# Moving GpSimd's diagonal product to another place in its queue, in a chunked delta-rule operator stage

### What is the reference?

```python
A = jnp.where(strict, jnp.einsum('bhnld,bhnmd->bhnlm', k, k) * decay * beta[..., :, None], 0.0)
rhs = jnp.concatenate([v * beta[..., None], k * (beta * jnp.exp(gc))[..., None]], axis=-1)
sol = lax.linalg.triangular_solve(A + jnp.eye(L, dtype=A.dtype), rhs,
                                  left_side=True, lower=True, unit_diagonal=True)
u, w = sol[..., :Dv], sol[..., Dv:]
...
def step(state, inp):
    u_c, w_c, attn_c, q_c, k_c, d_c = inp
    delta = u_c - jnp.einsum('bhlk,bhkv->bhlv', w_c, state)
    o_c = jnp.einsum('bhlk,bhkv->bhlv', q_c, state) + jnp.einsum('bhlm,bhmv->bhlv', attn_c, delta)
    state = d_c[..., None, None] * state + jnp.einsum('bhlk,bhlv->bhkv', k_c, delta)
    return state, o_c
```

### Which lines change?

`diagonal(1)` moves on GpSimd's queue from behind `mask(1, 4)` to behind `mask(1, 0)` (and behind `chunk_ends(1)` in the `rwc` call), so ahead of `mask(1, 1)`. `diagonal(2)` moves from behind `mask(2, 4)` to the end of turn `i == 1`, behind `mask(2, 0)` (and `chunk_ends(2)`), so ahead of `mask(2, 1)`. `diagonal(0)` stays. The semaphores and the operands are the same.

```diff
                     mask(i, 3)
                     mask(i, 4)
-                    if i:
-                        diagonal(i)
                     if nxt:
                         mask(i + 1, 0)
                         if not delta:
                             chunk_ends(i + 1)
+                        diagonal(i + 1) if i == 0 else None
+                    if i == 1:
+                        diagonal(MIX_T - 1)
```

### What did one profiled run look like?

The page is one execution under the profiler, slowest core; times in us unless marked ns, Lnnn a source line. Parts: engine busy times, 40 slices in busy tenths (PEclk is TensorE's granted clock), DMA queues, the critical chain, the costliest instruction groups (busy, mean ns, idle before and its releaser), DMA issues. The chain is left out here.

```text
span 2358.6 us, 35779 instructions
## 1 busy us (share of the span) xinstructions
PE 2209.3 (94%) x13998; PEld 1744.0 (74%) x13998; DVE 1302.4 (55%) x1703; ACT 913.3 (39%) x1428; POOL 141.5 (6%) x113
## 2 busy tenths in 40 slices
PE   7998999999989999899999999998877689999999
PEld 5786788888866776678888877777857337888887
DVE  4564476663477776376664366783444673533333
ACT  4444432222345555542222355552212443423222
POOL 0000011110000000001110000001322110000000
PEclk9999999999999999999999999999979879999999
DMA  6330333333313220323333323230000002333332
GB/s 224 106 124 19 106 93 99 95 98 98 98 54 112 71 71 26 97 75 104 99 89 100 97 71 96 72 89 20 4 2 3 13 1 73 116 98 95 96 94 71
DMA packets 52583, 186.96 MB, mean 79 GB/s; under 512 B 5712, under 2 KB 5968, under 8 KB 52336
## 3 DMA queue, kind: packets, MB, share of 16 engines
q1 hardware_dynamic: 52176, 184.69, 25.8%
q10 hardware_dynamic: 288, 0.58, 0.1%
HBM read 183.15 MB, written 2.10 MB: 79 GB/s over the span
## 5 line engine op out<-in xcount | busy, mean ns | idle before, releaser
L263 PE MATMUL tail_banks<-tail_r_hi,tail_w_hi 128*128 128x512 f32 x1344 | 529.9, 394 | 7.7 <-DVE tail_r_lo L1648 7.4
L265 PE MATMUL tail_banks<-tail_r_hi,tail_w_lo 128*128 128x512 f32 x1344 | 523.1, 389 | 0.0
L264 PE MATMUL tail_banks<-tail_r_lo,tail_w_hi 128*128 128x512 f32 x1344 | 523.1, 389 | 0.0
L263 PEld LDWEIGHTS tail_banks<-tail_r_hi,tail_w_hi 128*128 128x128 f32 x1344 | 252.3, 188 | 67.9 <-DVE tail_r_lo L1648 7.5
L264 PEld LDWEIGHTS tail_banks<-tail_r_lo,tail_w_hi 128*128 128x128 f32 x1344 | 252.4, 188 | 54.6 <-issue 3.3
L265 PEld LDWEIGHTS tail_banks<-tail_r_hi,tail_w_lo 128*128 128x128 f32 x1344 | 252.3, 188 | 52.9
L248 DVE TENSOR_TENSOR tail_w_lo<-ring,tail_w_hi 128x1024 fp32r<-128x1024 f32 x168 | 241.4, 1439 | 90.1 <-ACT tail_w_hi L242 86.8
L242 ACT ACTIVATE tail_w_hi<-ring 128x1024 fp32r<-128x1024 f32 x168 | 176.6, 1056 | 229.2 <-PE tail_banks L265 226.8
L263 PE MATMUL ff_banks<-ff_r_hi,ff_w_hi 128*128 128x512 f32 x512 | 200.0, 391 | 0.0
L265 PE MATMUL ff_banks<-ff_r_hi,ff_w_lo 128*128 128x512 f32 x512 | 199.2, 389 | 0.0
L264 PE MATMUL ff_banks<-ff_r_lo,ff_w_hi 128*128 128x512 f32 x512 | 199.2, 389 | 0.0
(11 more groups left out here) (476 smaller groups left out, 3565.5 us busy)
## 6 DMA issues: line engine op xcount, KB each, us to landing
ring<-weights SPq DMA_DIRECT2D x315, 512.0 KB, 3.6
na_bias<-window_bias SPq DMA_DIRECT2D x16, 512.0 KB, 5.6
da_rel<-t_rel SPq DMA_DIRECT2D x8, 448.0 KB, 4.4
X<-xT SPq DMA_DIRECT2D x1, 2048.0 KB, 8.9
outT<-X SPq DMA_DIRECT2D x8, 256.0 KB, 2.1
const<-consts SPq DMA_DIRECT2D x1, 1328.5 KB, 14.4
tail_pt<-pT SPq DMA_DIRECT2D x2, 512.0 KB, 3.6
H<-lora ACTq DMA_DIRECT2D x1, 384.0 KB, 3.0
```

Source lines behind the costliest of these rows:

```text
L263: pe.matmul(psum, hi, self.r_hi[:, rhs_slot, :], start=start, stop=False)
L264: pe.matmul(psum, hi, self.r_lo[:, rhs_slot, :], start=False, stop=False)
L265: return pe.matmul(psum, lo, self.r_hi[:, rhs_slot, :], start=False, stop=stop)
```

### What were the times without the change?

| what | value |
|---|---|
| median of 3 runs | 2357.94 us (2357.62 to 2360.4) |
| profiled execution, its own time | 2360.4 us |
| span of the profile | 2358.6 us, 35779 instructions |
| TensorE matmul (PE) busy | 2209.3 us (94%) |
| VectorE (DVE) busy | 1302.4 us (55%) |
| ScalarE (ACT) busy | 913.3 us (39%) |
| GpSimd (POOL) busy | 141.5 us (6%) |
| granted TensorE clock, mean | 0.975 |
| diagonal products of `rwc` (L2522) | 3, first at 1626.0, last at 1698.2 us, 1050 ns |
| diagonal products of `gdc` (L2522) | 3, first at 1734.4, last at 1811.0 us, 1047 ns |
| masks (L2545) | 30, from 1622.1 to 1809.7 us, 1267 ns |

### What happened to the run time?

Slower: a run takes 0.69% more time than it did.

The changed kernel took 2375.36 us (median of 4 runs, 2374.49 to 2376.17) against 2357.78 us before (median of 4 runs, one more than in the table above, 2357.23 to 2360.4): 17.6 us slower by the medians, ratio 1.0069, 95% interval 1.0058 to 1.0082. The spans of the two profiled executions are 2373.2 and 2358.6 us, 14.6 us apart.

A forecast was written before the change was run, and what follows sets the result against it. The prediction took TensorE to set the pace in one serial chain per tile. Four waits of 3.2 us make 12.9, less about 1.9 for a gap, plus 0.5 for clock: +11.5 us, so 2369.5 us, range 2365 to 2374.

The forecast's parts named there:

- The old place cost nothing: GpSimd behind the last masks: a diagonal product ends 1.59 us before the next mask, so taking it away gains 0.
- A wait of 3.9 us, four times, less 0.7 us that was idle anyway: TensorE's XT step behind mask(i, 1), tiles 1 and 2, both calls: 3.2 us net each, 12.9 us in all.
- Issue gaps hidden in the waits: TensorE behind one of the delayed steps: a 1.87 us gap may be hidden in the new wait, taking off about 1.9.
- Clock lost to the idle time: TensorE, from the added idle time: lost clock may add about 0.5 us.
- The strongest rival: Behind the late masks: several issue gaps absorbed, each wait costs about 1 us, time 2362, within 0.2%; chance of same 0.06.

### Why the prediction had the direction and the mechanism right and the size wrong

**The main cause of the measured loss** is a wait at the head of GpSimd's in-order queue. `mt` is the matrix that VectorE writes for each tile, and `di` its diagonal, which GpSimd's product makes. The product waits until the `mt` of the tile before is written, because `di` is one buffer. At the new place it stands ahead of a mask that TensorE needs earlier than `mt` is done, and the mask waits with it. TensorE, which waited for no mask at that step before, stood 3.8 to 3.9 us four times, in tiles 1 and 2 of both calls (`rwc` first, then `gdc`). With a second buffer for `di` and the products at the same new places the kernel took 2362.43 us against 2360.86 for the kernel before, ratio 1.0005 (0.9993 to 1.0017), so the loss goes with the wait. With the wait alone and the products at their old places it took 2370.73 us, ratio 1.0039 (1.0022 to 1.0056). The Trainium skill, page "TensorE: Matmul & The Clock Gate", in the section "Architectural detail: the array is 16× 32×32, not 1× 128×128", says that GpSimd's cores take their queue in strict order. The trace agrees: the mask's own release, TensorE's step of the level before, had come by 1773.5 us, when ScalarE copied its result, and the mask still started at 1780.43 us, behind the product of 1779.42.

**The old place cost nothing: right.** The prediction read that the product ran in idle time of GpSimd, 1.59 us before the next mask. After the change that idle time is 2.60 us, and the mask still starts when TensorE is through its last level.

**A wait of 3.9 us, four times, less 0.7 us that was idle anyway: right.** Predicted was 4 x 3.2 = 12.9 us. Between the two traces TensorE's step starts later by 3.94, 3.93, 3.96 and 3.95 us than the step before it explains, and the wait of about 0.7 us behind each is gone: 15.8 - 2.9 = 12.9 us. With the products moved in the first call only, so two waits of four, 7.0 us were lost.

**Issue gaps hidden in the waits: right in kind, too small.** An issue gap is idle time of TensorE in which the profile shows nothing that it waited for. The prediction took off 1.9 us for one gap. The trace shows three of TensorE's gaps gone, of 1.7, 0.8 and 0.7 us, and one new one of 0.2: 3.0 us.

**Clock lost to the idle time, put at 0.5 us: this is the step that failed.** Its size was guessed, with no row under it. It is measured in the four stretches from the mask that opens tile 1 or 2 to the mask that opens the next tile (in tile 2, to its last mask). They grew by 13.5 us, and 12.9 - 3.0 is 9.9, so 3.6 us are left, seven times the guess. A second reading does not need the other terms: TensorE's busy time in these stretches, for the same instructions, grew by 1.12, 1.48, 0.08 and 1.41 us, which is 4.1 us. So the clock's part is about 4 us, with some tenths open. The granted clock right behind the four waits, in the changed kernel:

```profile
1663.70:1668.10 4.40, 4.35 (x158) 4.36 (x162) 0.00 (x0) 0.60 (x1) 1.28 (x1) 0.61 0.01 4
1693.40:1697.90 4.50, 4.41 (x162) 4.41 (x164) 0.00 (x0) 0.60 (x1) 1.31 (x2) 0.62 0.01 4
1781.70:1786.80 5.10, 5.06 (x152) 5.06 (x154) 0.69 (x1) 1.68 (x3) 1.27 (x1) 0.67 0.01 3
1814.20:1817.60 3.40, 3.32 (x98) 3.32 (x100) 0.00 (x0) 0.60 (x1) 1.28 (x2) 0.54 0.02 5
```

In the kernel before, the same steps, and then the two slow places that it has itself in `gdc`:

```profile
1658.35:1663.90 5.55, 3.28 (x170) 3.03 (x166) 1.31 (x3) 0.60 (x1) 1.27 (x1) 1.00 0.01 3
1685.50:1689.00 3.50, 2.96 (x168) 2.85 (x163) 1.29 (x3) 0.60 (x1) 1.27 (x1) 1.00 0.00 0
1771.35:1774.00 2.65, 2.08 (x110) 1.97 (x103) 1.32 (x3) 0.60 (x1) 1.28 (x1) 1.00 0.00 0
1799.07:1801.70 2.63, 2.06 (x107) 1.95 (x102) 1.31 (x3) 0.60 (x1) 1.27 (x1) 1.00 0.00 0
...
1764.20:1768.50 4.30, 4.23 (x63) 4.26 (x65) 0.57 (x1) 0.60 (x1) 1.26 (x1) 0.60 0.01 4
1792.00:1796.20 4.20, 4.13 (x62) 4.16 (x64) 0.57 (x1) 0.60 (x1) 1.27 (x1) 0.60 0.00 0
```

Between full and half rate (2.4 and 1.2 GHz) a mean of 0.54 to 0.67 says that most of the time there ran at the lower level. One step of 32 matmuls took 1.97 us instead of 1.10 (rwc, tile 1). The four waits did not cost the same: in tile 1 of `gdc` the slow place of before, at 1764.20, is gone (the same steps ran at 1.00, 1772.20 to 1774.90), so the new one behind the wait only took its place, and TensorE's busy time rose by 0.08 us. Why it is gone stays open.

With four matmuls of constants put into each wait, the clock right behind all four was 1.00, TensorE's own work took no longer than before the change, and the stretches were 2.7 us shorter. So the fall of the clock comes from the idle wait. The kernel as a whole was not faster (2375.11 against 2374.72 us), as an issue gap came back and the part between the two calls took 1.5 us more. The Trainium skill, the same page, Part 1, states that the throttled clock is the default state and that activity releases it. The trace agrees: granted 0.61 behind a wait of 3.8 us, 1.00 at the same step without the wait, and 1.00 with the wait filled.

The sum is then 12.9 - 3.0 + 3.6 = 13.5 us, where 12.9 - 1.9 + 0.5 = 11.5 us was predicted. In the trace the miss is 2 us, and the clock makes more of it than the gaps, which pull the other way.

**The range ended too low.** It ended at 2374, 16 us above the time before; the median came out at 2375.36, 17.6 above. The profile accounts for 13.6 us in the two calls and 1.0 us outside of them. The other 3 us are not in the profile pair. The profiled execution of the kernel before was its slowest of four, 2360.4 us against 2357.2 to 2357.9, which explains most of it. The 29 single runs on record of the changed kernel lie between 2370.47 and 2379.10 us. In a later series on one chip 23 runs of the kernel before spread from 2356.51 us at a mean granted clock of 0.977 to 2368.41 us at 0.970. On a further chip the changed kernel was 15.5 us slower by the medians, ratio 1.0059 (1.0045 to 1.0073). What in the unprofiled runs makes up the difference between 13.6 and 15.5 or 17.6 us stays open; it is no larger than that spread. A range that left out this spread was too narrow: with 13.5 in place of 11.5 us the forecast would have been 2371.5 us, and the median still 3.9 us above it.

**The strongest rival fell.** It had each wait cost about 1 us, since many issue gaps would be absorbed. Three gaps were absorbed, 3.0 us out of 12.9, and the four stretches grew by 3.4 us each on the mean.

### What carries over to other kernels?

On an in-order queue, an instruction with a late semaphore delays all behind it. Add up when its semaphore comes, its own time and the time of the instruction behind it, and compare the end with when that result is first needed. Here `mt` was done 1.55 us after TensorE wanted the mask's result; the rest of the 3.9 us was the product (1.05 us) and the mask (1.27 us), and with the wait but without the product TensorE stood 2.8 us. If a free place is needed for such an instruction, a second buffer takes the wait away, as it did here; then look at what runs beside it, since in `gdc` the product and a VectorE operation slowed each other (1.49 and 1.53 us instead of 1.05 and 0.68) and TensorE stood 0.85 us longer, twice. Where a change adds idle time on TensorE, price the clock from the trace's own slow stretches (the same step at 1.10 and at 1.97 us) instead of adding a token, and look whether such a slow stretch is there already. Set the range no narrower than the spread of the unchanged kernel's runs.

### What did the runs show of the hardware?

Behind a wait of 3.8 us on TensorE the mean granted clock was 0.54 to 0.67 all four times, and 1.00 all four times when matmuls of constants filled the wait. Shorter waits did it too: with waits of 2.8 us (the wait without the moved product) the two stretches of `rwc` were granted 0.94 and 0.92, where the kernel before has 1.00 twice, and TensorE's busy time in the four stretches rose by 2.2 us instead of 4.1. The kernel before fell to 0.60 right behind issue gaps of 1.38 us in `gdc`, twice; behind the first of these gaps the changed kernel stayed at 1.00. TensorE's issue gaps (1.7, 0.8 and 0.7 us) vanished when it had stood at an added wait in the same stretch, and one came back with 1.10 us when matmuls filled the wait, so an added wait costs less than its length by such gaps. And the unchanged part between the two calls took from 30.49 us at a granted clock of 0.83 to 35.20 us at 0.76 in different kernels, with 33.71 us at 0.75 between them, so a few microseconds come and go there, only in part with the clock.

GpSimd's product and a VectorE operation with two inputs, run at the same time, took 1.49 and 1.53 us; apart they took 1.05 and 0.68 us.
